# Three transformer blocks in one kernel: attention's pieces queued ahead of the other chains in every step, and the rotation queued one row tile at a time

## The edit

In `pump`, the attention piece from `loq` is queued before the pieces of the chains in `hiq`, and not after them. `qk_rope` handles one row tile (`tt`), and `heads` queues it twice, with a step between the two except for the last unit of a mixer. The wait between rotation and turn, in steps, goes from 4 to 5 for mixer B and from 6 to 5 for mixer A; for the last unit it stays 1.

```diff
-WAITS = ((4, 1), (6, 1))
+WAITS = ((5, 1), (5, 1))
...
     def pump(self, prepare=True):
-        for g in list(self.hiq):
-            try:
-                next(g)
-            except StopIteration:
-                self.hiq.remove(g)
         while self.loq:
             try:
                 next(self.loq[0])
                 break
             except StopIteration:
                 self.loq.popleft()
+        for g in list(self.hiq):
+            try:
+                next(g)
+            except StopIteration:
+                self.hiq.remove(g)
         if self.late and prepare:
             self.hurry()
...
                 self.add("qk_sum", a, n)
                 yield
                 yield
-                self.add("qk_rope", a, n, u, early)
+                self.add("qk_rope", a, n, u, early, 0)
+                if not early:
+                    yield
+                self.add("qk_rope", a, n, u, early, 1)
                 self.busy[p] = False
                 for _ in range(wait):
                     yield
...
-    def qk_rope(a, n, u, early):
+    def qk_rope(a, n, u, early, tt):
...
-        for tt in range(2):
-            q, b, tv = a.sq[n % 2][tt], v5(a.qn[tt], 64), v5(a.tp[tt], 16)
-            W.wait_ge(a.S["tab"], 1)
-            W.wait_ge(a.S["qn"], 2 * n + tt + 1)
...
+        q, b, tv = a.sq[n % 2][tt], v5(a.qn[tt], 64), v5(a.tp[tt], 16)
+        W.wait_ge(a.S["tab"], 1)
+        W.wait_ge(a.S["qn"], 2 * n + tt + 1)
...
```

More of the change, by code:

```diff
@@ L1051, in qk_sum @@
         power(a.ss, 16).then_inc(a.S["rs"], 1)
-    def qk_rope(a, n, u, early):
+    def qk_rope(a, n, u, early, tt):
         blocks = qk_units(a.ng)[n % len(qk_units(a.ng))]
         v5 = lambda ap, d: ap.rearrange("p (j s h d) -> p j s h d", j=2, s=2, d=d)
-        for tt in range(2):
-            q, b, tv = a.sq[n % 2][tt], v5(a.qn[tt], 64), v5(a.tp[tt], 16)
-            W.wait_ge(a.S["tab"], 1)
-            W.wait_ge(a.S["qn"], 2 * n + tt + 1)
[L1060 to L1068, removed]
+        q, b, tv = a.sq[n % 2][tt], v5(a.qn[tt], 64), v5(a.tp[tt], 16)
+        W.wait_ge(a.S["tab"], 1)
+        W.wait_ge(a.S["qn"], 2 * n + tt + 1)
+        for bl, block in enumerate(blocks):
+            for i in range(2):
+                s = by_head(a.GS, block, tt, slice(8 * i, 8 * i + 8))
+                t = g.tensor_tensor(tv[:, bl, :, :, 8 * i:8 * i + 8], b[:, bl, :, :, 8 - 8 * i:16 - 8 * i], s, ALU.mult)
+        t.then_inc(a.S["mul"], 1)
+        W.wait_ge(a.S["mul"], 2 * n + tt + 1)
+        W.wait_ge(a.S["rot"], 2 * n + tt + 1)
+        o = v3(q)[:, :, 0:16]
+        g.tensor_tensor(o, o, a.tp[tt].rearrange("p (h d) -> p h d", d=16), ALU.add).then_inc(a.S["rope"], 1)
     def third_tables(c, m):
@@ L1481, in qk_rope @@
         W.wait_ge(a.S["tab"], 1)
[L1482 to L1497, removed]
+        q, b = a.sq[n % 2][tt], a.qn[tt]
+        if n:
+            W.wait_ge(a.S["rope"], 2 * (n - 1) + tt + 1)
+        if early:
+            W.wait_ge(a.S["early"], tt + 1)
+        else:
+            W.wait_ge(S["slot"], unit_end(K, u))
+        src = b if early else unit_banks(u)[tt]
+        rs = bc(a.ss[:, 8 * tt:8 * tt + 8].unsqueeze(2), [P, 8, 64])
+        v.tensor_tensor(v3(b), v3(src), rs, ALU.mult).then_inc(a.S["qn"], 1)
+        W.wait_ge(a.S["qn"], 2 * n + tt + 1)
+        for bl, block in enumerate(blocks):
+            gc = by_head(a.GC, block, tt, slice(0, 64))
+            t = v.tensor_tensor(v5(q)[:, bl], v5(b)[:, bl], gc, ALU.mult)
+        t.then_inc(a.S["rot"], 1)
     def scores(a, k):
```

## The computation

```python
hn = rmsnorm(x, attn_norm[i])
# mixer A: three dilated patterns of 16 heads; mixer B: one pattern
qkv = hn @ w_qkv
q = apply_partial_rope(rmsnorm(q, q_gain), cos, sin)   # the first 16 of 64 elements of a head
k = apply_partial_rope(rmsnorm(k, k_gain), cos, sin)
o = softmax(q @ k.T * ATTN_SCALE + mask) @ v           # mixer A: one softmax over its three patterns
x = x + o @ w_o
x = x + conv_ffn(rmsnorm(x, ffn_norm[i]), ...)
```

## Baseline

| | before |
|---|---|
| median of 3 runs (lowest to highest) | 1342.09 us (1339.07 to 1344.93) |
| the profiled execution: its time, its span | 1342.42 us, 1340.6 us |
| TensorE matmul busy | 1267.0 us, 95% |
| VectorE busy | 834.9 us, 62% |
| ScalarE busy | 667.1 us, 50% |
| GpSimd busy | 178.5 us, 13% |
| TensorE busy in 90 to 230 us (mixer A) | 134.06 of 140 us |
| TensorE busy in 230 to 352 us (mixer A) | 108.84 of 122 us |
| TensorE busy in 555 to 600 us (mixer B) | 42.33 of 45 us |
| TensorE busy in 600 to 690 us (mixer B) | 80.62 of 90 us |
| TensorE busy in 897 to 960 and 960 to 1140 us (third block) | 55.91 of 63 and 171.66 of 180 us |

### Profiler output for the unedited kernel

One profiled execution on the slowest core, in us unless ns is written; L12 is line 12 of the kernel. 1 busy time (PEld: TensorE's weight loads), 2 busy tenths in 40 slices (PEclk: granted clock), 3 DMA queues, 4 the chain that ended last, 5 costly groups with the idle time before them and its releaser, 6 DMA issues.

```text
span 1340.6 us, 19439 instructions
## 1 busy us (share of the span) xinstructions
PE 1267.0 (95%) x7834; PEld 1106.5 (83%) x7834; DVE 834.9 (62%) x1432; ACT 667.1 (50%) x1086; POOL 178.5 (13%) x228
## 2 busy tenths in 40 slices
PE   6999999998799999998989999998888999999998
PEld 4877788776699999776769999977877977899997
DVE  5586546755566666765566666675787456654443
ACT  5445444534455555655555555565763334544442
POOL 0073203622000000032200000011026000000000
PEclk9999899989899999999989999999999999999999
DMA  6642324413145555443224555446232124355551
GB/s 259 220 157 97 120 98 165 149 63 118 40 150 207 185 184 188 153 172 123 95 95 159 208 183 183 171 172 228 95 138 82 64 94 185 138 180 189 189 189 63
DMA packets 27977, 199.40 MB, mean 149 GB/s; under 512 B 3104, under 2 KB 3120, under 8 KB 4592
## 3 DMA queue, kind: packets, MB, share of 16 engines
q1 hardware_dynamic: 26928, 192.98, 39.7%
q0 software_dynamic: 816, 4.88, 1.0%
q10 hardware_dynamic: 144, 0.30, 0.1%
HBM read 195.53 MB, written 2.62 MB: 148 GB/s over the span
## 4 chain that ended last, share of the span: by engine, by line
PE 81%; DVE 8%; ACT 6%; POOL 3%; issue 2%; DMA 1%; POOLq 0%; DVEq 0%; ACTq 0%
PE ps L1914 29%; PE ps L1896 20%; PE ps L1929 18%; PE ps L2014 3%; PE ps L2115 2%; DVE wl L1423 2%; POOL small L1037 2%; ACT wh L1179 2%; PE ps L1965 2%; PE ps L2000 1%; PE ps L1876 1%; PE ps L1949 1%; DVE arena L1681 1%; DVE arena L1492 1%; DVE arena L1496 1%
## 5 line engine op out<-in xcount | busy, mean ns | idle before, releaser
L1179 ACT ACTIVATE wh<-raw 128x1024 fp32r<-128x1024 f32 (+1 forms) x366 | 374.2, 1050 | 310.5 <-PE ps L1914 188.2
L1423 DVE TENSOR_TENSOR wl<-raw,wh 128x1024 fp32r<-128x1024 f32 (+1 forms) x366 | 438.3, 1223 | 96.1 <-ACT wh L1179 96.0
L1037 POOL TENSOR_TENSOR small<-small,keep 128x16 f32<-128x16 f32 (+2 forms) x36 | 76.2, 2116 | 908.8 <-DVE small L1436 523.0
L1914 PE MATMUL ps<-XH,wh 128*128 128x256 f32 x1152 | 189.0, 287 | 0.0
L1914 PE MATMUL ps<-XL,wh 128*128 128x256 f32 x1152 | 187.0, 285 | 0.0
L1914 PE MATMUL ps<-XH,wl 128*128 128x256 f32 x1152 | 185.9, 284 | 0.0
L1914 PEld LDWEIGHTS ps<-XH,wh 128*128 128x128 f32 x1152 | 162.7, 194 | 3.9 <-issue 1.7
L1914 PEld LDWEIGHTS ps<-XL,wh 128*128 128x128 f32 x1152 | 161.2, 194 | 0.0
L1914 PEld LDWEIGHTS ps<-XH,wl 128*128 128x128 f32 x1152 | 159.8, 193 | 0.0
L1896 PE MATMUL ps<-wh,XL 128*128 128x512 f32 (+1 forms) x496 | 149.9, 406 | 0.3 <-DVE XL L1451 0.3
L1896 PE MATMUL ps<-wh,XH 128*128 128x512 f32 (+1 forms) x496 | 143.7, 413 | 3.6 <-ACT wh L1179 3.5
(11 more groups left out here) (204 smaller groups left out, 1293.6 us busy)
## 6 DMA issues: line engine op xcount, KB each, us to landing
raw<-in_w SPq DMA_DIRECT2D x181, 1024.0 KB, 4.9
scr<-arena POOLq DMA_DIRECT2D x1, 1536.0 KB, 8.6
raw<-in_w SPq DMA_DIRECT2D x2, 528.0 KB, 3.5
x<-in_x SPq DMA_DIRECT2D x2, 512.0 KB, 4.9
arena<-scr POOLq DMA_DIRECT2D x1, 1024.0 KB, 6.9
out<-x SPq DMA_DIRECT2D x2, 512.0 KB, 2.6
arena<-in_a POOLq DMA_DIRECT2D x1, 992.0 KB, 5.2
arena<-in_c POOLq DMA_DIRECT2D x1, 908.0 KB, 5.1
```

The lines of the kernel that those rows point to most:

```text
L1037: return g.tensor_tensor(v, v, K.kt["mhalf"][:, 0:n], ALU.pow)
L1179: s.activation(K.wh[n % RING][:, o], K.raw[n % RAW][:, o], ACT.Copy).then_inc(S["hi"], 1)
L1423: v.tensor_tensor(K.wl[n % RING][:, o], K.raw[n % RAW][:, o], K.wh[n % RING][:, o].bitcast(F32), ALU.subtract).then_inc(S["lo"], 1)
L1914: e = pe.matmul(o, wt[:, j, cols], xa[:, 4 * si + j, :], start=i == 0 and si == 0 and nt % 2 == 0, stop=i == 11 and si == 1, skip_group_ch ...
```

## A guess before measuring

TensorE was taken as the bound in the two attention blocks, with only its idle times to win. The terms -7 - 3.5 - 5 + 6 gave -9.5 us, with the third block at zero: forecast 1333 us, between 1324 and 1344.

## Timing with the edit

The edit saved 1.0% of the run time.

The changed kernel takes 1326.45 us (median, 1326.16 to 1329.44) where the kernel before, beside it, takes 1341.3 us: a ratio of 0.9895 with a 95% interval of 0.9881 to 0.9909, or 14.9 us less. The profiled execution took 1326.34 us, with a span of 1324.5 us.

A forecast was written before the change was run, and what follows sets the result against it.

The forecast's parts named there:

- The copy waits: First mixer: matmuls of the weighted values wait seven times, 10.2 us, for a VectorE copy; some 7 us go.
- The scores' waits: First mixer: scores wait six times, 4.5 us, for ScalarE's copy of turned queries and keys; some 3.5 us go.
- The second mixer: Second attention block: the scores' single wait and part of the turns' waits for the rotation go, 5 us in all.
- The two parts named: Second mixer: the scores' single 3.9 us wait, and about 2 of the 3.3 us that turns wait for the rotation.
- The longer ends: Ends of both mixers: attention starts later, leaving four bare steps without projection work, about 1.5 us each, costing 6 us.

## Afterwards

### Why the prediction was right, and which term of its sum was missing

The main cause of the 14.9 us (1341.3 to 1326.45 us) is that the rotation of queries and keys stands as two pieces on VectorE. VectorE works through its queue in order, and before the change the late copy of an attention item waited behind both row tiles of a rotation, 3 us of work; now it stands between them. With this split alone the kernel took 1325.82 us, as little as with the whole change; with the new order alone 1335.94 us, against 1340.79 us for the kernel before. With the copy delayed again at four items by a needless reduction on VectorE, the whole gain was gone (1342.83 us). The Trainium skill says of VectorE that its queue is one in-order queue ("DVE: scalar operands, raw-bit mode, write accounting and state across instructions", section "Flops that outlive an instruction"). The trace agrees, with the copy at 113.08 us behind both tiles before and at 110.08 us between them after.

The prediction named the right waits, and gave the sum -9.5 us and a forecast of 1333 us. Point by point:

- *The copy waits, 7 us to go.* They went from 10.2 to 4.3 us, and the four that stood behind a rotation from 7.9 to 0.5 us. The size was near, but the prediction gave the credit to the order as well, and that was wrong: with the order alone they stayed at 10.3 us, since attention also starts a step later and its copy lands behind the two tiles again. The split alone brought them to 3.1 us.
- *The scores' waits, 3.5 us to go.* All 4.5 us went, and the order did it: they are 4.5 us with the split alone and gone with the order alone. Yet the order is worth nothing in the time beside the split (1325.64 us with both and the second mixer's wait at 3, 1325.82 us with the split alone). Beside the split it gains 7.5 us in the first mixer up to the second slot of the output projection (277.8 to 270.4 us) and loses 5.3 us behind it (50.6 to 55.9 us).
- *The second mixer, 5 us.* The two parts named, 3.9 us and about 2 us, add up to 5.9 and not to 5. The single wait of the scores went from 3.9 to 0.7 us, the turns' waits only from 3.3 to 2.7 us: 3.8 us. Waits for ScalarE's copies took 1.4 us of that back.
- *The longer ends, 6 us to lose for four steps without projection work, at 1.5 us each.* The price was the mean of other waits, and no row showed such a step. In the first mixer, one step later, the last part grew by 5.75 us, and the new order alone made it 54.9 us instead of 50.1 us. In the second mixer the two further steps of waiting made the stage 5.1 us longer between two traces, all of it busy time at a lower clock (0.93 against 0.99), though the time of the kernel without them can't be told apart. So the term was too small.
- *The missing step: no term for the clock.* The sum gave each wait its own length. By mixer it comes to -9.0 us for the first and -0.5 us for the second; measured were -14.6 us and -1.1 us. So the difference lies in the first mixer: 10.4 us less idle time, near the sum, and 4.3 us by which the same matmuls are busy for less time, for which the sum had nothing. Before the change, a wait of 2.02 us that ended at 136.5 us was followed by 1.2 GHz until 143.6 us, and one of 2.03 us that ended at 290.0 us by 1.2 GHz until 297.2 us. In the changed kernel the granted clock is 1.00, that is 2.4 GHz, from 24 to 294 us. With four waits put back by the reduction, the first mixer up to the second slot of the output projection had 7.5 us more idle time and 6.6 us more busy time. So the waits cost about twice their length, and part of what the clock gave in the middle of the mixer was lost again at its end.

That the forecast came within 6.6 us is in part luck: up to the second slot of the output projection the first mixer gained 20.4 us, some 8 of them in busy time that the sum left out, and the parts that grew cost more than the sum allowed.

The Trainium skill names such an effect in "TensorE: Matmul & The Clock Gate", section "A second HAM failure mode: psum-queue depth-cycling": frequent short idle times of TensorE between groups of matmuls let the clock swing between its two levels, and the throughput pays for the swings. The trace of the run with the waits put back agrees in part: the granted clock was 0.57 from 114 to 118 us behind a wait of 1.60 us, but the four waits lay far apart, from 112 to 287 us.

Of the 4.3 us of shorter busy time, stretches of 1 us counted by their clock put about 2.9 us on the clock (22.2 us of busy time at half clock in the first stage before, 16.4 us after, each worth half); the other 1.4 us aren't settled.

### What to carry to other kernels

Where an in-order engine serves a chain with slack and another that the bottleneck waits for, cut the pieces of the first to the slack of the second: here one cut in a 3 us block gave 1.1% (1340.79 to 1325.82 us). Queueing the urgent piece first in its step is not the same, since it only helps if the long piece of the step before isn't still ahead of it; look at the engine's timeline for what stands directly in front of the late instruction. And when TensorE is the bound, price its short waits at more than their length, and look for stretches at half clock behind them.

### What the runs showed of the hardware that was not expected

Single waits of TensorE between 1.6 and 2.8 us were followed by 3 to 7 us at half clock, but not each time: before the change the 1.95 us wait that ended at 113.8 us was followed by full speed, and the 2.02 us wait that ended at 136.5 us by half. The changed kernel and the kernel with only the second mixer's wait altered have the same instructions in the first mixer, and there the same wait of 2.8 us for the rotation was followed by full speed in the one (clock 1.00 from 294 to 298 us) and by half clock in the other (0.57 from 294 to 298 us). This makes the same program's time vary: that mixer took 326.2 and 330.0 us, with 16 and 25 us of busy time at half clock. The kernel with the order alone took from 1327.9 to 1343.2 us from run to run, at mean granted clocks from 0.986 down to 0.972 and 0.970 in the two slowest.
